# Transposing transfers, a lane shuffle for the rotary pairs, token-major router logits and a later cast in a decoder layer

### What is the reference?

```
mod = silu(c) @ w_ada + b_ada                 # shift, scale, gate, twice
h    = rmsnorm(x, g_mix) * (1 + sc1) + sh1
proj = h @ w_in                               # 1024 x 2304
dq, dk, dv, sq, sk, sv = split(proj)
rope(x) = x * cos + concat([-x2, x1]) * sin   # on dq, dk, sq, sk; halves of 32 in a head of 64
o_diff = rmsnorm(softmax(q0 k0) v - lam * softmax(q1 k1) v)   # 4 heads, causal
o_swa  = banded attention, window 128, 8 query heads, 2 kv heads, sinks
x  = x + gt1 * (concat(o_diff, o_swa) @ w_out)
h2 = rmsnorm(x, g_ffn) * (1 + sc2) + sh2
logits = h2 @ [w_route_group, w_route_expert] + b             # 1024 x 20
y  = top-1 group, top-2 experts of 16 SwiGLU experts
out = rmsnorm(x + gt2 * y, g_final)
```

### Which lines change?

The turn of each normalized tile (step tr) and of each attention output tile (step bt) on TensorE, with ScalarE's copy behind it, becomes a transposing transfer issued by SyncE. The rotary columns are reordered in the weights so that partners stand 16 apart within 32 partitions; VectorE swaps them with a shuffle out of PSUM, the sine product moves from VectorE to GpSimd, and the rotary matmul and ScalarE's cast (step pb) go. The router logits come out with tokens on partitions, so their turn (step lgt) goes. The bf16 cast of the second norm moves from step d2 to a step h2c at the end of the round; the squares of both norms write their unused result to h2f in place of hb.

```diff
@@ s56_steps
-            for i in range(NT + 6):
-                add("lgt", i - 6)
+            for i in range(NT + 5):
                 add("logit", i - 5)
                 add("d2", i - 3)
-                add("bt", i - 1)
                 add("otld", i)
                 ...
                 add("d1", i - 2)
+                add("h2c", i - 3)
@@ mix_pe
-                elif k == "tr":
-                    ...
-                    for kk in range(8):
-                        i_ = e.transpose(out=pbv[...], in_=hb[x["hs"]][...], identity=ident_b[:])
 (step pa, before its 8 matmuls)
-                    e.wait_ge(SEM["act_hT"], x["seq"] * NT + 4 * j + 4)
+                    for i in range(4):
+                        e.wait_ge(SEM[f"l_hT{i}"], 16 * (x["seq"] * NT // 4 + j + 1))
-                elif k == "pb":
-                    e.wait_ge(SEM["act_qr"], x["r"] + 1)
-                    e.matmul(bank(x["bank"]), lhsT=rt_b[:], rhs=qraw_s[x["r"] % 2][:], start=True, stop=True)
-                elif k == "bt":
-                    ...
-                        i_ = e.transpose(out=pbv[...], in_=ot[...], identity=ident_b[:])
 (step logit)
-                        i_ = e.matmul(bank(x["bank"])[0:20, 0:128], lhsT=wr_f[:, kk, :], rhs=h2Tf[:, kk, :], ...)
+                        i_ = e.matmul(bank(x["bank"])[:, 0:20], lhsT=h2Tf[:, kk, :], rhs=wr_f[:, kk, :], ...)
-                elif k == "lgt":
-                    e.transpose(out=bank(x["bank"])[:, 0:20], in_=lgT[0:20, :], identity=ident_f[0:20, 0:20])
@@ mix_act
-                elif k == "tr":
-                    e.copy(out=hT[...], in_=bank(x["bank"])...)
-                elif k == "pa":
-                    e.copy(out=qraw_s[x["r"] % 2][:], in_=bank(x["bank"]))
-                elif k == "bt":
-                    e.copy(out=oTt[x["gt"] % 2][:], in_=bank(x["bank"])...)
-                elif k == "d2":
+                elif k == "h2c":
+                    waits(e, x["hbw"])
                     e.wait_ge(SEM["pool_h2"], x["gt"] + 1)
                     e.copy(out=hb[x["hs"]][:], in_=h2f[x["hs"]][:])
@@ mix_dve
 (step pa)
-                    e.wait_ge(SEM["act_qr"], r + 1)
+                    e.wait_ge(SEM["bg_full"], x["full"])
+                    e.stream_shuffle(out=sh_s[r % 2][:], in_=bank(x["bank"]), mask=SWAP)
                     e.tensor_tensor(out=rt1_s[r % 2][:], in0=bank(x["bank"]), in1=cosb[...], op=ALU.mult)
-                elif k == "pb":
-                    e.tensor_tensor(out=rt2[:], in0=bank(x["bank"]), in1=sinb[...], op=ALU.mult)
@@ mix_pool
-                elif k == "pb":
+                elif k == "pa":
+                    e.wait_ge(SEM["dve_sh"], r + 1)
+                    e.tensor_tensor(out=rt2[:], in0=sh_s[r % 2][:], in1=sinb[:, cs], op=ALU.mult)
                     ...
                     e.tensor_tensor(out=DST[x["dst"]][:, cs], in0=rt1_s[r % 2][:], in1=rt2[:], op=ALU.add)
@@ mix_sp
+                elif k == "tr":
+                    waits(e, x["tw"])
+                    e.wait_ge(SEM["pool_hb"], gi + 1)
+                    e.dma_start_transpose(out=hT[:, :, t * 128:(t + 1) * 128], in_=hb[x["hs"]][:])
 (step otld)
-                    e.dma_start(out=ot[:], in_=od[gt * 128:(gt + 1) * 128, :])
+                    e.dma_start_transpose(out=oTt[gt % 3][:], in_=od[gt * 128:(gt + 1) * 128, :])
```

More of the change, by code:

```diff
@@ L162, in build_nc @@
         wub = [rA.alloc(f"wub{i}", [128, 8, 256], BF16) for i in range(2)]
-        qraw_s = [rA.alloc(f"qraw{i}", [128, 512], BF16) for i in range(2)]
+        sh_s = [rA.alloc(f"sh{i}", [128, 512], F32) for i in range(2)]
         rt1_s = [rA.alloc(f"rt1_{i}", [128, 512], F32) for i in range(2)]
@@ L176, in build_nc @@
         hb = [rA.alloc(f"hb{i}", [128, D], BF16) for i in range(2)]
-        ot = rA.alloc("ot", [128, D], BF16)
-        oTt = [rA.alloc(f"oTt{i}", [128, 8, 128], BF16) for i in range(2)]
+        oTt = [rA.alloc(f"oTt{i}", [128, 8, 128], BF16) for i in range(3)]
         h2Tf = rA.alloc("h2Tf", [128, 8, 128], F32)
-        lgT = rA.alloc("lgT", [128, 128], F32)
         bst = [rA.alloc(f"bst{i}", [128, 512], F32) for i in range(2)]
@@ L243, in build_nc @@
         signal("bg_full", "sc_full", "av_done",
-               "act_self", "act_silu", "act_rs1", "act_hT", "act_v", "act_qr", "act_pr", "act_oT", "act_rs2",
+               "act_self", "act_silu", "act_rs1", "act_v", "act_pr", "act_rs2",
                "act_h2c", "act_h2T", "act_route", "act_ev", "act_consts",
-               "dve_self", "dve_consts", "dve_ada", "dve_A1", "dve_A2", "dve_nrm", "dve_v", "dve_rt1", "dve_rt2",
-               "dve_mask", "dve_of", "dve_ss", "dve_osb", "dve_osw", "dve_res", "dve_d2", "dve_h2T", "dve_lgT", "dve_lg",
+               "dve_self", "dve_consts", "dve_ada", "dve_A1", "dve_A2", "dve_nrm", "dve_v", "dve_rt1", "dve_sh", "pool_rt2",
+               "dve_mask", "dve_of", "dve_ss", "dve_osb", "dve_osw", "dve_res", "dve_d2", "dve_h2T", "dve_lg",
                "dve_route", "dve_route1", "dve_route2", "dve_msum", "dve_idx", "dve_cstg",
                "pool_ms", "pool_hb", "pool_rope", "pool_wob", "pool_h2", "mix_done")
-        signal("l_cact", "l_ident", "l_wsci", "l_c1", "l_c2", "l_c3", "l_dlam", "l_late", "l_tok", "l_rope", "l_A1", "l_B1", "l_A2", "l_B2",
-               "l_ot", "st_tab0", "st_tab", "l_wcast")
+        signal("l_cact", "l_ident", "l_wsci", "l_c1", "l_c2", "l_dlam", "l_late", "l_tok", "l_rope", "l_A1", "l_B1", "l_A2", "l_B2",
+               *[f"l_oT{i}" for i in range(3)], "st_tab0", "st_tab", "l_wcast", *[f"l_hT{i}" for i in range(4)])
         signal(*[f"l_adst{i}" for i in range(3)], *[f"l_bst{i}" for i in range(2)], *[f"st_mod{i}" for i in range(2)])
@@ L502, in build_nc @@
                 sl = x["hs"] = HN[gi]
-                bk = use_bank(x, pos)
-                FREE[bk] = [("act_hT", gi + 1)]
-                HB[sl] = [("bg_full", x["full"])]
+                HB[sl] = [(f"l_hT{gi % 4}", 16 * (gi // 4 + 1))]
+                x["tw"] = [("bg_full", HTL[x["seq"] - 1])] if x["seq"] else []
             elif k == "wld":
@@ L514, in build_nc @@
                 FREE[bk] = [(nm, x["val"])]
-                WEND[x["wn"]] = x["full"]
+                WEND[x["wn"]] = HTL[x["seq"]] = x["full"]
             elif k == "pa":
@@ L520, in build_nc @@
                 FREE[bk] = [("dve_rt1", r + 1)]
-                WEND[x["wn"]] = x["full"]
-                x["qw"] = [("bg_full", RB[r - 2])] if r >= 2 else []
-            elif k == "pb":
[L524 to L527, removed]
                 x["dw"] = [("sc_full", SLAST[x["dst"]])] if x["dst"] in SLAST else []
                 ROPE[x["dst"]] = r + 1
+                WEND[x["wn"]] = HTL[x["seq"]] = x["full"]
             elif k in ("S", "SS"):
@@ L588, in build_nc @@
                     x["odw"] = []
-                x["ow"] = [("bg_full", OTV[x["gt"] - 1])] if x["gt"] else []
-            elif k == "bt":
[L591 to L594, removed]
+                x["ow"] = [("bg_full", CV[("t", x["gt"] - 3)])] if x["gt"] >= 3 else []
             elif k == "outp":
@@ L620, in build_nc @@
                 bk = use_bank(x, pos)
-                FREE[bk] = [("dve_lgT", x["gt"] + 1)]
+                FREE[bk] = [("dve_lg", x["gt"] + 1)]
                 CV[("f", x["gt"])] = x["full"]
-                x["ow"] = [("bg_full", CV[("g", x["gt"] - 1)])] if x["gt"] else []
-            elif k == "lgt":
-                bk = use_bank(x, pos)
-                FREE[bk] = [("dve_lg", x["gt"] + 1)]
-                CV[("g", x["gt"])] = x["full"]
             elif k == "wpre":
-                x["bg"], x["sc"], x["rope"] = T.now("bg_full"), T.now("sc"), T.now("pb")
+                x["bg"], x["sc"], x["rope"] = T.now("bg_full"), T.now("sc"), T.now("pa")
                 x["act_v"], x["dve_v"] = T.now("act_v"), T.now("dve_v")
@@ L649, in wready @@
             e.wait_ge(SEM[f"l_wub{x['wn'] % 2}"], 16 * (x["wn"] // 2 + 1))
+        SWAP = list(range(16, 32)) + list(range(16))
         DST = {"q0": qT[0][:], "k0": kT[0][:], "q1": qT[1][:], "k1": kT[1][:], "wk": swk[:]}
@@ L766, in mix_pe @@
                     waits(e, x["free"])
-                    e.wait_ge(SEM["act_oT"], x["gt"] + 1)
+                    e.wait_ge(SEM[f"l_oT{x['gt'] % 3}"], 16 * (x["gt"] // 3 + 1))
                     e.wait_ge(SEM["pool_wob"], 8 * (x["seq"] + 1))
                     for kk in range(8):
-                        i_ = e.matmul(bank(x["bank"]), lhsT=oTt[x["gt"] % 2][:, kk, :], rhs=wob[:, kk, half * 512:(half + 1) * 512],
+                        i_ = e.matmul(bank(x["bank"]), lhsT=oTt[x["gt"] % 3][:, kk, :], rhs=wob[:, kk, half * 512:(half + 1) * 512],
                                       start=(kk == 0), stop=(kk == 7))
@@ L785, in mix_pe @@
                     for kk in range(8):
-                        i_ = e.matmul(bank(x["bank"])[0:20, 0:128], lhsT=wr_f[:, kk, :], rhs=h2Tf[:, kk, :], start=(kk == 0), stop=(kk == 7))
```

(48 more changed lines are left out.)

67 lines of the change are left out of this document (24 added, 43 removed).

### What did one profiled run look like?

One profiled execution on the slowest core, in us unless ns is written; L12 is line 12 of the kernel. 1 busy time (PEld: TensorE's weight loads), 2 busy tenths in 40 slices (PEclk: granted clock), 3 DMA queues, 4 the chain that ended last, 5 costly groups with the idle time before them and its releaser, 6 DMA issues.

```text
span 4512.5 us, 75723 instructions; the slowest of 8 cores (4367.3 to 4512.5 us)
## 1 busy us (share of the span) xinstructions
PE 3082.6 (68%) x23023; PEld 1684.9 (37%) x23023; DVE 1876.3 (42%) x3973; ACT 1886.8 (42%) x2978; POOL 1417.8 (31%) x1105
## 2 busy tenths in 40 slices
PE   2568855677764577774567776455578877877887
PEld 0225533444443344442334444233234433433443
DVE  0125644344455334544544445524334332333344
ACT  0226554344445244443534444323245443443454
POOL 0222314122313312222412221311445544553554
PEclk7789977888977788886888998578799988998999
DMA  9433653324433344244321111263596899899662
GB/s 171 145 104 58 90 109 108 97 75 93 92 73 104 99 107 94 63 89 89 117 83 62 60 50 36 75 209 101 143 260 180 256 297 332 242 286 315 182 189 66
DMA packets 264427, 609.26 MB, mean 135 GB/s; under 512 B 93920, under 2 KB 143840, under 8 KB 250224
## 3 DMA queue, kind: packets, MB, share of 16 engines
q0 software_dynamic: 141072, 363.55, 32.2%
q1 hardware_dynamic: 122976, 240.87, 16.7%
HBM read 933.51 MB, written 170.33 MB: 245 GB/s over the span
## 4 chain that ended last, share of the span: by engine, by line
PE 38%; DMA 15%; issue 14%; DVE 11%; ACT 9%; POOL 6%; another core or an unknown queue 4%; SPq 1%; DVEq 1%; ACTq 0%; POOLq 0%
PE ps L1373 8%; PE ps L695 7%; DMA W_x<-wsc_gu,B_wix 4%; PE ps L770 4%; DMA W_x<-wsc_d,B_wix 4%; PE ps L727 3%; PE ps L1381 3%; POOL A_h2f L1211 3%; PE ps L786 3%; ACT A_pT L861 3%; PE ps L711 2%; PE ps L686 2%; PE ps L668 2%; ACT A_qraw L844 2%
## 5 line engine op out<-in xcount | busy, mean ns | idle before, releaser
L861 ACT ACTIVATE A_pT<-ps 128x1024 bf16<-128x1024 f32 (+3 forms) x768 | 695.7, 914 | 594.9 <-PE ps L711 442.5
L695 PE MATMUL ps<-A_hT,A_wub 128*128 128x512 bf16 x1664 | 442.1, 413 | 142.5 <-DVE A_rt L1079 85.2
L1373 PE MATMUL ps<-W_x,B_hgT 128*128 128x512 bf16 x1392 | 357.4, 416 | 172.2 <-DMA W_x<-wsc_gu,B_wix 104.0
L727 PE MATMUL ps<-A_dv,A_pT 128*128 128x129 bf16 x4352 | 396.9, 236 | 76.3 <-DVE A_pT L1090 34.8
L1556 DVE SCALAR_TENSOR_TENSOR B_am<-ps,B_cwab,B_sg 128x512 bf16<-128x512 f32 x174 | 130.7, 751 | 583.5 <-ACT B_sg L1451 230.6
L727 PEld LDWEIGHTS ps<-A_dv,A_pT 128*128 128x128 bf16 x4352 | 305.3, 105 | 172.9 <-issue 114.0
L1079 DVE TENSOR_TENSOR A_rt<-ps,A_cosb 128x512 f32<-128x512 f32 x208 | 143.8, 691 | 453.6 <-ACT A_qraw L844 448.6
L1211 POOL TENSOR_TENSOR A_h2f<-A_h2f,P_B 128x1024 f32<-128x1024 f32 x64 | 151.5, 2367 | 569.5 <-DVE A_h2f L1150 569.5
L1373 PE MATMUL ps<-W_y,B_hgT 128*128 128x512 bf16 x1392 | 320.6, 384 | 0.5 <-issue 0.3
L1184 POOL TENSOR_TENSOR A_hb<-A_h2f,P_B 128x1024 bf16<-128x1024 f32 x64 | 154.3, 2411 | 514.2 <-DVE A_h2f L1064 514.2
L711 PE MATMUL ps<-A_qT,A_kT 64*128 64x128 bf16 x4352 | 253.6, 233 | 73.6 <-ACT A_pT L861 40.3
(11 more groups left out here) (197 smaller groups left out, 5491.2 us busy)
## 6 DMA issues: line engine op xcount, KB each, us to landing
A_xs<-x SPq DMA_DIRECT2D x128, 512.0 KB, 4.3
xhd<-A_xs SPq DMA_DIRECT2D x64, 512.0 KB, 3.3
Ada_adst<-w_ada SPq DMA_DIRECT2D x8, 2048.0 KB, 10.2
A_wub<-wsc_in SPq DMA_DIRECT2D x32, 512.0 KB, 4.4
wsc_gu<-w_gate POOLq DMA_DIRECT2D x16, 1024.0 KB, 23.6
wsc_gu<-w_up POOLq DMA_DIRECT2D x16, 1024.0 KB, 25.6
wsc_d<-w_down POOLq DMA_DIRECT2D x16, 1024.0 KB, 26.2
A_xs<-w_out SPq DMA_DIRECT2D x32, 512.0 KB, 4.4
```

What stands on the lines that cost most here:

```text
L695: i_ = e.matmul(pb, lhsT=w[:, kk, col * 128:(col + 1) * 128], rhs=hT[:, kk, j * 512:(j + 1) * 512], start=(kk == 0), stop=(kk == 7))
L727: i_ = e.matmul(bank(ob)[:, m * 129:(m + 1) * 129], lhsT=pt[:, o0:o0 + 128], rhs=dv[:, x["c0"] + ci, h, :], start=(x["c0"] == 0 and ci == ...
L861: e.activation(out=dst, in_=src, func=AF.Exp, scale=0.125).then_inc(SEM["act_pr"], 1)
L1373: i_ = e.matmul(bank(bk), lhsT=hgT[n % 2][:, k, :], rhs=wset[n % 2][ex][:, part + k * 512:part + (k + 1) * 512], start=(k == 0), stop=(k = ...
```

### How long did it take before?

| | before |
|---|---|
| median of 3 runs | 4526.14 us (4506.28 to 4536.49) |
| profiled execution, time | 4514.01 us |
| span of its slowest core (core 1) | 4512.5 us |
| spans of all cores | 4367.3 to 4512.5 us |
| granted clock, cores | 0.844 to 0.851 |
| busy, share of span | PE 68%, DVE 42%, ACT 42%, POOL 31% |

### What did the forecast say?

The mixing stage's length was put on TensorE's in-order queue, its work plus waits on other engines. From 4,526 us, less 250 of work and 150 of waits, about 25 put back: 4,150 us, range 3,980 to 4,350.

### Did it help?

The kernel now needs 9.1% less time.

| | before | after |
|---|---|---|
| median | 4574.09 us (4506.28 to 4653.01, 10 runs) | 4174.56 us (4088.20 to 4442.91, 10 runs) |
| ratio | | 0.9088, 95% interval 0.8985 to 0.919 |
| profiled execution, time | 4514.01 us | 4129.20 us |
| its slowest core, span | 4512.5 us (core 1) | 4127.7 us (core 1) |
| granted clock of that core | 0.845 | 0.848 |

The account below looks back on a forecast made before the run.

Parts of the forecast that it names:

- About 250 us of TensorE work go: Mixing stage, TensorE: turn of h 46 us, turn of attention output 46, rotary product 86, router product 70, together about 250 us.
- The router term: Router product on TensorE: 145 us for all tiles, half taken away with 20 moving columns for 128, 70 us, weight loads staying.
- 150 us of the 371 us of waits before removed steps are gained: TensorE's waits before the rotary product and both turns, 371 us: 40%, 150 us, gained; part comes back at its next step.
- The late cast makes this safe rather than adding to the sum: ScalarE's second-norm cast no longer holds exponentials behind GpSimd (159.3 us in 1,500 us); makes the 40% safe, adds nothing.
- The turns are 92 us of work and part of 167 us of waits: Turns of h and attention output on TensorE: 46 us of work each; waits before them 111.5 and 55.2 us.
- GpSimd gains about 270 us in a stage where it is a quarter busy: Mixing stage: GpSimd takes on 208 products near 1.3 us, about 270 us, while a quarter busy.
- A lower granted clock under a denser TensorE: About 25 us put back for a lower clock under denser TensorE work and for the transposing transfers' latency.
- from about 250 to 2,950 us: The mixing stage, the stretch on which the change was said to act; the tail with the experts untouched.
- The other side, slow transfers: 128 transposing transfers, ten or more us each on one in-order queue, hold TensorE more: about 4,650 us; chance of slower 0.07.

### Why the time fell by 9%, and why the prediction came out near

The forecast was 4,150 us from 4,526 us, 8% faster; measured were 4,174.56 us, a ratio of 0.9088. Direction and size held. The sum behind it had its parts wrong, and that it came out near is in part luck.

The main cause, shown by doing and undoing the parts: less TensorE work and fewer stops of TensorE's in-order queue, about half each. Up to the experts TensorE's busy time fell from 2,017 to 1,807 us and its idle time from 1,149 to 929 us. The whole kernel went from 4,396 to 3,962 us by its median core on a die that was little disturbed; the savings and costs below are by the same measure. The parts, on top of the kernel before with the unused squares written to another tile (that alone saved 50 us):

- The late cast of the second norm saved 160 us added alone; undone from the changed kernel it cost 118 us. It takes no work from TensorE: this is ScalarE no longer standing for GpSimd's sum (175.2 us in 2,000 us with the cast early again). TensorE's idle time fell by 114 us, and the same products took 38 us less, at a granted clock of 0.87 against 0.84 to 0.85 between 300 and 2,500 us. So about a quarter of this part came with the higher clock.
- The rotary part (no cast on ScalarE and no second product on TensorE between projection and VectorE) saved 174 us alone and cost 129 us undone. TensorE's busy time moved by 94 and 91 us, its idle time by 82 and 41 us: more than half of this part is work, mostly the product itself (84.4 us in the kernel before).
- The turns by transposing transfers and the token-major logits together saved 169 us without cast and rotary part. Undone from the changed kernel, the router part cost 84 us and the turns nothing: with both turns back on TensorE the kernel took 3,963 us.

The parts overlap. Added alone the three lines above sum to 503 us of the 384 that they save together; undone one by one, with the turns at 1 us, to 332 us. Each relieves the same queue, so a part that is worth nothing beside the others need not be so alone.

Point by point:

- **"About 250 us of TensorE work go."** Its busy time fell by 193 us on the profiled core (3,082.6 to 2,889.9). The router term was mis-sized: 70 us forecast for the product, 17 measured (143.9 to 126.8 us). An fp32 weight load of 128 columns took 196 ns against 109 ns for 20, and a product with 20 columns 269 ns against 302 with 128.
- **"150 us of the 371 us of waits before removed steps are gained."** TensorE's idle time, span less busy, fell by 192 us (1,429.9 to 1,237.8). The size was fair, the addresses were not. The 112 us wait before the turn of h gained nothing beside the other parts: with the turns back it returned (134.4 us in 2,000 us) and the time did not move, since TensorE then waited less elsewhere. And of the waits before the rotary product some belonged to the cast: the late cast, with the squares' tile, cut them from 165.7 to 103.8 us.
- **"The late cast makes this safe rather than adding to the sum."** This step failed. The cast was a part of the first rank, 160 us alone. In the kernel before ScalarE stood 196 us in 2,000 us for GpSimd's sum, with exponentials and rotary casts queued behind it, and TensorE stood behind those.
- **"The turns are 92 us of work and part of 167 us of waits."** The work went: with the turns back TensorE was busy 56 us longer up to the experts. But its idle time was 47 us shorter, so this step failed too, the other way. The transfers are quick enough (median 3.7 and 4.7 us to landing), but SyncE now waits in its own list for GpSimd before it can issue later loads: the first scores start at 354.1 us in place of 319.7 us with the turns on TensorE. That loss, about 30 us, eats most of the 40 that the attention stages gain.
- **"GpSimd gains about 270 us in a stage where it is a quarter busy."** It gained 243 us of products, but they were not free: three of VectorE's operations on two SBUF inputs slowed by 30 to 55%. With the sine product on VectorE instead, the kernel took the same (3,969 us).
- **"A lower granted clock under a denser TensorE."** Not seen: 0.845 before, 0.848 after.
- **The stage "from about 250 to 2,950 us".** It reached from the first scores at 328 us to the experts at 3,210 us on the profiled core; nothing in the sum hangs on it.
- **The other side, slow transfers:** it did not come.

So errors in opposite directions met: too much for the router product and, beside the other parts, for the turns; nothing for the cast. What stays open is how the 169 us of turns and router part split where the others are missing, as they were only added together. The router part itself is open as well: undone it cost 84 us, for 17 us of product and 15 us of turns. It also takes away one trip a tile through the two PSUM banks, but no run separates the two; the run that put it back also wrote the sine product over the shuffled tile. Why the tile of the squares was worth 50 us was not tried either; ScalarE's wait before the early cast was shorter with it (131 us against 196 us in 2,000 us), and it also changes which engine waits for a free tile. And why the granted clock rose with the late cast no run shows.

### What carries over to other kernels?

When several engines walk one list in order, price a step by its busy time and also by how long it makes its queue stand for another engine: a cast moved to a later place in the list, which takes no work from any engine, saved 160 us alone. Undo a part as well as add it alone, for parts that relieve one queue overlap: the 128 tile turns were worth nothing beside the other parts. A wait in the table names the last link only: before pricing it, follow what the named engine was standing for. And where an edit moves work to a queue, SyncE's included, look at what is queued behind it.

### What did the runs show of the hardware?

- Three of VectorE's operations with two inputs in SBUF slowed while GpSimd had 208 more products of 1.17 us: masks 303 to 471 ns, sum of squares 431 to 558 ns, output scaling 422 to 618 ns; with the product on VectorE 342, 413 and 503 ns. Operations with an input in PSUM did not change (351 ns; 691 and 690 ns), nor did the first norm's scaling, with both inputs in SBUF (1,276 ns throughout). Told apart operation by operation in the changed kernel (core 5, 500 to 2,500 us), a mask took 289 ns with no GpSimd operation in its time and 835 ns with one, the sum of squares 293 and 970 ns, the operation that reads PSUM 351 ns either way; the norm's scaling never met a GpSimd operation. The Trainium skill, SBUF — State Buffer, "SBUF: two separate sides", states that a VectorE operation with two SBUF inputs and a GpSimd operation that reads SBUF take a shared port pair in turn, the whole instruction long; by that rule the three should slow and those that read PSUM should not, and the traces agree.
- The shuffle of 128x512 float32 out of PSUM took 731 ns, 43 ns longer than the product that it replaced (688 ns).
- A transposing transfer of 128x1024 bf16 landed after 3.7 us (from SBUF) and 4.7 us (from HBM), median; the plain load of the same 256 KB took 3.0 us. Its issue held SyncE's queue for 1.22 us from SBUF and 1.34 us from HBM (median), a plain one for 0.38 us. The Trainium skill, Advanced Engine Details and Errata, "X-Bar Transpose (TRN2)", calls transposing transfers as fast as regular ones; from HBM the landing here took 4.7 us against 3.0, and the measurement decides.
